# An encoder layer on eight cores: the long sequence's tiles and two Fourier transforms run between the matmuls of the down-projection, and all streamed weights share one ring

### Which function is being tuned?

```python
def mixer_block(h, pos, ...):
    z = rms_norm(h, norm_g) @ w_in                    # q 512 | k 128 | v 128 | u 512 | g 2048
    q, k = rope_partial(q, pos), rope_partial(k, pos)
    a = window_attention(q, k, v, sink) @ w_attn_out  # band of +-128, 16 meta keys, sink
    f = fourier_mix(u) @ w_fourier                    # real part of fft2 over (sequence, 128 channels)
    gates = sigmoid(g + b_gate)
    return (gates[..., :1024] * a + gates[..., 1024:] * f) @ w_out

h = h + mixer_block(h, ...)
h = h + square(relu(rms_norm(h) @ w_mlp_up)) @ w_mlp_down   # 1024 -> 4096 -> 1024
return rms_norm(h)
```

### What does the change do?

- The long tiles (`SL`) and the transforms FP[1] and FS leave the first block. That holds only the 33 prompt tiles and FP[0].
- The down-projection of a strip has 64 slots of four 512-column matmuls. `beside(st, slot)` puts the steps of a tile in slots behind each other: transposes in its slot, u two slots on, q three, v and k four, the rope's permutation six. A tile with keys has six slots, another one three, in strips 1 to 5. FP[1] is in strip 0, A of FS in strip 6, B and C in strip 7.
- `Wg` and `Wout` are cast to bf16 scratch once and then streamed in each strip; gate, out, up and down weights (8 + 4 + 16 + 16 loads of 512 KB a strip) go through one ring of eight buffers.
- SyncE's queue issues the ring's loads, the long tiles' loads and, for these tiles, the stores of u, the transposed tile and V, in one program order. The down weights are cast in strip 0, behind the front.
- The sink term is read by a broadcast pattern and no longer from a tile.

```diff
+NRING, NCH = 8, 44
-    w_g = din("w_g", [D, 2048])
+    w_g = din("w_g", [8, 128, 2048])
-    w_out = din("w_out", [D, D])
+    w_out = din("w_out", [4, 128, 2048])
+    RTL, RML, RFL = ("tl", banks[4:6]), ("ml", banks[6:8]), ("fl", banks[4:8])
+    begin = {}
+    st_, s_ = 1, 4
+    for i in range(SL.N):
+        if s_ > (55 if i in SL.ki else 58):
+            st_, s_ = st_ + 1, 4
+        begin[i] = (st_, s_)
+        SL.par[i] = st_ % 2
+        s_ += 6 if i in SL.ki else 3
+    for (F, kind, st, a, b) in ((FP[1], "A", 0, 3, 27), (FP[1], "B", 0, 36, 60), (FS, "A", 6, 4, 57), (FS, "B", 7, 3, 41),
+                                (FS, "C", 7, 44, 63)):
+        m0, m1 = F.first(kind), F.last(kind) + 1
+        for m in range(m0, m1):
+            f_begin[(F.tag, m)] = (st, a + (b - a) * (m - m0) // (m1 - m0))
+    def behind(st, slot):
+
+        return st * NCH + 28 + slot // 4 + NRING + 1
+    for i in range(SL.N):
+        if i >= 3:
+            st, s = begin[i - 3]
+            load_at.setdefault(behind(st, s - 2), []).append(("x", i, 0))
...
+            def beside(st, slot):
+
+                for i in tiles_at(st, slot):
+                    pe_transposed(e, SL, i)
+                for i in tiles_at(st, slot - 6):
+                    pe_permuted(e, SL, i)
+                for i in tiles_at(st, slot - 2):
+                    pe_product_u(e, SL, i)
+                for i in tiles_at(st, slot - 3):
+                    pe_product_q(e, SL, i)
+                for i in tiles_at(st, slot - 4):
+                    pe_product_vk(e, SL, i)
+                for (F, m) in f_at(st, slot):
+                    pe_fourier(e, F, m, RFL)
...
+                                ins = e.matmul(b.tile[:, :], lhsT=actT[:, i * 4 + f, t * 128:(t + 1) * 128],
+                                               rhs=w[:, f, :], start=(i == 0 and f == 0), stop=(i == 7 and f == 3))
...
+                            beside(st, hf * 32 + i * 4 + t)
...
+            for j in range(NS * NCH):
+                for (what, a, m) in load_at.get(j, []):
+                    if what == "x":
+                        load_tile(a)
+                    elif what == "first":
+                        first_loads(a)
+                    elif what == "xnT":
+                        store_xnT(e, SL, a)
+                    elif what == "u":
+                        store_u(e, SL, a)
+                    elif what == "V":
+                        store_V(e, SL, a)
+                    else:
+                        loads_behind(e, a, m)
+                load_ring(j)
+                st, k = divmod(j, NCH)
+                if k == 7:
+                    if st:
+                        for t in range(4):
+                            e.wait_ge(S_fin.sem, S_fin.after((st - 1) * 4 + t))
+                            e.dma_start(out=y_dst(st - 1, t), in_=xh[:, t, :]).then_inc(S_yo[t].sem, 16)
+                        settled(st - 1)
+                    if st == 8:
+                        load_fT(8)
+                    load_x(st)
```

More of the change, by code:

```diff
@@ new lines, in build_program @@
+    pts_off = A.cur
+    pts = [A.alloc([128, 512], BF16) for _ in range(4)]
+    ptm = A.alloc([128, 512], BF16)
+    q_off = A.cur
+    qT = A.alloc([128, 4, 512], BF16)
+    kT = A.alloc([128, 768], BF16)
+    Vp = A.alloc([128, 6, 192], BF16)
+    assert relu_off + 8 * FW <= A.cur and pts_off + 3 * 4096 <= A.cur
+    x0_off = A.cur
+    xnT0 = A.alloc([128, 4, 8, 128], BF16)
+    pa = A.sub()
+    x1_off = A.cur
+    xnT1 = A.alloc([128, 4, 8, 128], BF16)
+    aT = A.alloc([128, 4, 512], BF16)
@@ L357, in take, with stored, all_stored @@
         return b
[L362 to L376, removed]
+    def stored(e, slot, m):
+        s_ = slot[m % len(slot)]
+        e.wait_ge(s_.sem, s_.after(m // len(slot)))
+    def all_stored(e, slot, n):
+        for m in range(max(0, n - len(slot)), n):
+            stored(e, slot, m)
+    tiles_p = [dict(sq=0, src=meta[:, :], n=128, nu=NMETA, uto=[(s, u_p[s, 0:NMETA, :]) for s in range(2)], kvb=18,
+                    qt=None)]
+    ends = []
     for s in range(2):
@@ L379, in build_program @@
             r0 = NMETA + j * 128
[L380 to L397, removed]
+            tiles_p.append(dict(sq=s, src=xp[s, j * 128:(j + 1) * 128, :], n=128, nu=128,
+                                uto=[(s, u_p[s, r0:r0 + 128, :])], kvb=j, qt=s * 16 + j))
@@ new lines, in build_program @@
+        ends.append(len(tiles_p) - 1)
+    tiles_l = [dict(sq=2, src=xsr[LS - HALO:LS, :], n=128, nu=128, uto=[], kvb=0, qt=None)]
+    for j in range(64):
+        tiles_l.append(dict(sq=2, src=xsr[j * 128:(j + 1) * 128, :], n=128, nu=128,
+                            uto=[(2, u_s[j * 128:(j + 1) * 128, :])], kvb=j + 1 if j < 17 else None,
+                            qt=32 + j if j < 16 else None))
+    keys, rest = tiles_l[0:18], tiles_l[18:65]
+    tiles_l = []
+    for k, t in enumerate(keys):
+        tiles_l += [t] + rest[47 * k // 18:47 * (k + 1) // 18]
@@ L439, in build_program @@
         so_after.append(so_now[k % 8])
-    order_f = [FS, FP[0], FP[1]]
     place = {}
-    i_m = ends[0] + 7
-    for (F, i0, i1) in ((FS, ends[2] + 4, i_m), (FP[0], i_m + 2, N + 2)):
-        where = [(i, q) for i in range(i0, i1) for q in range(4)]
-        slots_f = []
-        for m, s in enumerate(F.steps):
-            if m and s[0] != F.steps[m - 1][0]:
-                slots_f += [None] * (12 if F.long else 8)
-            slots_f.append(m)
-            if s[0] == "B" and s[2] == 4:
-                slots_f.append(None)
-        for k, m in enumerate(slots_f):
-            if m is not None:
-                place.setdefault(where[k * len(where) // len(slots_f)], []).append((F, m))
@@ L457, in build_program @@
-    in_tail = [(FP[1], m) for m in range(len(FP[1].steps))]
+    where = [(i, q) for i in range(ends[0] + 5, N + 2) for q in range(4)]
+    slots_f = []
+    for m, s in enumerate(FP[0].steps):
+        if m and s[0] != FP[0].steps[m - 1][0]:
+            slots_f += [None] * 8
+        slots_f.append(m)
+        if s[0] == "B" and s[2] == 4:
+            slots_f.append(None)
+    for k, m in enumerate(slots_f):
+        if m is not None:
+            place.setdefault(where[k * len(where) // len(slots_f)], []).append((FP[0], m))
@@ new lines, in build_program, with read_by_pe @@
+    for i in range(SL.N):
+        st, s = begin[i]
+        if i in SL.qi:
+            load_at.setdefault(min(behind(st, s + 1), (st + 1) * NCH + 7), []).append(("xnT", i, 0))
+        if i in SL.ui:
+            load_at.setdefault(min(behind(st, s + 2), (st + 1) * NCH + 7), []).append(("u", i, 0))
+        if i in SL.kj:
+            load_at.setdefault(min(behind(st, s + 4), (st + 1) * NCH + 7), []).append(("V", i, 0))
+    def read_by_pe(e, S, i):
+        filled(e, S.key("vk" if i in S.ki else "u", i))
@@ new lines, in pe_transposed, with pe_product_u @@
+    def pe_transposed(e, S, i):
+        n = S.tiles[i]["n"]
+        e.wait_ge(S.S_xn.sem, S.S_xn.after(i))
+        for hf in range(2):
+            b = take(e, S.rt, S.key("T", i, hf))
+            for k in range(4):
+                kt = hf * 4 + k
+                ins = e.matmul(b.tile[:, k * 128:k * 128 + n], lhsT=S.xns[i % len(S.xns)][0:n, kt * 128:(kt + 1) * 128],
+                               rhs=ident[0:n, 0:n], start=True, stop=True)
+            ins.then_inc(b.full, 1)
+    def pe_product_u(e, S, i):
+        nu, xT = S.tiles[i]["nu"], S.xnT(i)
+        for hf in range(2):
+            freed(e, S.key("T", i, hf))
+        if i in S.ui:
+            b = take(e, S.rm, S.key("u", i))
+            for kt in range(8):
+                ins = e.matmul(b.tile[0:nu, :], lhsT=xT[:, kt, 0:nu], rhs=Wu[:, kt, :], start=(kt == 0), stop=(kt == 7))
+            ins.then_inc(b.full, 1)
@@ new lines, in pe_product_q, with pe_product_vk @@
+    def pe_product_q(e, S, i):
+        xT = S.xnT(i)
+        if i in S.qi:
+            b = take(e, S.rm, S.key("q", i))
+            for g in range(4):
+                for kt in range(8):
+                    ins = e.matmul(b.tile[:, g * 128:(g + 1) * 128], lhsT=Wqkv[:, kt, g * 128:(g + 1) * 128],
+                                   rhs=xT[:, kt, :], start=(kt == 0), stop=(kt == 7))
+            ins.then_inc(b.full, 1)
+    def pe_product_vk(e, S, i):
+        n, nu, xT = S.tiles[i]["n"], S.tiles[i]["nu"], S.xnT(i)
+        if i in S.ki:
+            b = take(e, S.rm, S.key("vk", i))
+            for kt in range(8):
+                e.matmul(b.tile[0:n, 0:128], lhsT=xT[:, kt, 0:n], rhs=Wqkv[:, kt, 640:768], start=(kt == 0), stop=(kt == 7))
+            for kt in range(8):
+                ins = e.matmul(b.tile[:, 128:128 + nu], lhsT=Wqkv[:, kt, 512:640], rhs=xT[:, kt, 0:nu],
+                               start=(kt == 0), stop=(kt == 7))
+            ins.then_inc(b.full, 1)
@@ new lines, in pe_permuted @@
+    def pe_permuted(e, S, i):
+        nu = S.tiles[i]["nu"]
+        if i in S.ki:
```

(175 more changed lines are left out.)

1955 lines of the change are left out of this document (963 added, 992 removed).

### What does the profiler show before the change?

How to read it: one execution, slowest core, us unless ns; L and a number is a source line. 1 busy time by engine, 2 the same in 40 slices (tenths; PEclk the granted TensorE clock), 3 DMA queues, 4 the chain that set the end, 5 groups by cost and what they waited for, 6 DMA issues and landing times.

```text
span 3004.0 us, 49460 instructions; the slowest of 8 cores (2990.9 to 3004.0 us)
## 1 busy us (share of the span) xinstructions
PE 2715.7 (90%) x16357; PEld 1347.1 (45%) x16357; DVE 1351.4 (45%) x1906; ACT 1069.0 (36%) x2109; POOL 602.2 (20%) x700
## 2 busy tenths in 40 slices
PE   4777777855679999999999999999999999999998
PEld 3444445533234444444444454444444444444453
DVE  3655544433435263453624446253452634446242
ACT  3656543433323241323414134241432414234131
POOL 2343233522412120111202112120121201112000
PEclk9999887977689999999999999999999999999999
DMA  7676789697893523444343433523444243443423
GB/s 198 208 222 203 232 257 230 161 211 199 159 160 122 165 92 132 134 134 146 109 156 109 139 119 134 174 85 120 147 134 154 99 147 120 137 130 122 159 85 119
DMA packets 162914, 455.14 MB, mean 152 GB/s; under 512 B 34965, under 2 KB 55725, under 8 KB 161907
## 3 DMA queue, kind: packets, MB, share of 16 engines
q1 hardware_dynamic: 142303, 381.14, 39.8%
q0 software_dynamic: 17200, 59.13, 9.6%
q10 hardware_dynamic: 3168, 11.72, 1.0%
HBM read 400.03 MB, written 96.72 MB: 165 GB/s over the span
## 4 chain that ended last, share of the span: by engine, by line
PE 67%; SPq 2%; DVE 1%; issue 1%; ACT 1%; POOL 1%; another core or an unknown queue 0%; DMA 0%; DVEq 0%; ACTq 0%; POOLq 0%
PE ps L1375 22%; PE ps L1361 19%; PE ps L1313 10%; PE ps L1344 3%; PE ps L1327 3%; PE ps L1322 3%; PE ps L1269 2%; SPq L1406 2%; PE ps L1240 1%; PE ps L1296 1%; PE ps L1336 1%; PE ps L1262 1%; DVE xn L1552 1%; ACT junk L1471 0%
## 5 line engine op out<-in xcount | busy, mean ns | idle before, releaser
L1375 PE MATMUL ps<-sb,sb 128*128 128x512 bf16 x3072 | 666.9, 379 | 0.4
L1361 PE MATMUL ps<-sb,sb 128*128 128x512 bf16 x2688 | 610.8, 381 | 7.7 <-DMA sb<-wup_bf 7.7
L1375 PEld LDWEIGHTS ps<-sb,sb 128*128 128x128 bf16 x3072 | 299.7, 98 | 365.6 <-issue 5.9
L1361 PEld LDWEIGHTS ps<-sb,sb 128*128 128x128 bf16 x2688 | 261.5, 98 | 324.9 <-issue 17.8
L1565 DVE TENSOR_TENSOR sb<-ps,sb 128x512 f32<-128x512 f32 x192 | 131.2, 689 | 589.9 <-PE ps L1375 542.3
L1616 DVE TENSOR_TENSOR sb<-sb 128x512 bf16<-128x512 f32 x384 | 264.9, 714 | 288.9 <-ACT sb L1535 286.2
L1535 ACT ACTIVATE sb<-ps 128x512 f32<-128x512 f32 x384 | 225.4, 598 | 402.0 <-PE ps L1361 367.3
L1313 PE MATMUL ps<-sb,sb 128*128 128x512 bf16 x1536 | 348.7, 380 | 0.2 <-issue 0.2
L1636 POOL TENSOR_TENSOR sb<-sb,sb 128x512 bf16<-128x512 bf16 x184 | 210.8, 1165 | 683.7 <-ACT sb L1483 683.6
L1662 POOL TENSOR_TENSOR mT<-sb,sb 128x512 bf16<-128x512 f32 x96 | 121.2, 1263 | 1065.7 <-DVE sb L1599 1065.7
L1471 ACT ACTIVATE xn<-sb 128x1024 bf16<-128x1024 f32 x48 | 50.1, 1045 | 635.9 <-DVE sb L1565 635.9
(11 more groups left out here) (128 smaller groups left out, 2758.3 us busy)
## 6 DMA issues: line engine op xcount, KB each, us to landing
sb<-wup_bf SPq DMA_DIRECT2D x192, 512.0 KB, 3.3
sb<-wdn_bf SPq DMA_DIRECT2D x192, 512.0 KB, 3.3
sb<-xsr SPq DMA_DIRECT2D x81, 512.0 KB, 4.9
sb<-xp SPq DMA_DIRECT2D x64, 512.0 KB, 7.8
yp<-sb SPq DMA_DIRECT2D x32, 512.0 KB, 3.9
xnT_scr<-sb SPq DMA_DIRECT2D x48, 256.0 KB, 6.9
sb<-xnT_scr SPq DMA_DIRECT2D x12, 1024.0 KB, 13.2
us<-u_s SPq DMA_DIRECT2D x19, 432.0 KB
```

The source lines that it names most:

```text
L1361: ins = e.matmul(b.tile[:, :], lhsT=wups[j % 3][:, kt, (f % 2) * 128:(f % 2 + 1) * 128], rhs=xnT[st % 2][:, :, kt, :], start=(kt == 0), st ...
L1375: ins = e.matmul(b.tile[:, :], lhsT=actT[:, i * 4 + f, t * 128:(t + 1) * 128], rhs=wdns[j % 4][:, f, :], start=(i == 0 and f == 0), stop=( ...
```

### How long did it take before?

| what | value |
|---|---|
| time, median of 3 | 3002.41 us |
| span of the profiled execution (slowest core) | 3004.0 us |
| spans of the 8 cores | 2990.9 to 3004.0 us |
| mean granted TensorE clock, both dies | 0.958, 0.957 |
| TensorE matmul busy | 2715.7 us (90%), 16357 matmuls |
| VectorE, ScalarE, GpSimd busy | 1351.4, 1069.0, 602.2 us |
| DMA | 455.14 MB, mean 152 GB/s |
| TensorE idle on VectorE's normalized tile, before 780 us | 47.3 us |

### Did it help?

Slower: a run takes 3.1% more time than it did.

The change makes the kernel slower: 3092.73 and 3098.8 us against 2996 to 3008 us before, a ratio of 1.0314 with a 95% interval of 1.0276 to 1.0353. (The median of all five runs, 3269.95 us, holds three in which the cores of one die ran at a lower clock; runs of that kind are left out of every time and ratio in this text, and where one of them was profiled the rows are of a core of the other die.) The profiled execution has a span of 3091.2 us, 87 us more than before.

What follows compares the result with a forecast made beforehand. The prediction took TensorE to bound the kernel from about 810 us on. Front 345, stage 3 as before 2229, moved work 285 and stalls 15 summed to 2874 us, range 2810 to 2950.

Steps and rivals of the forecast that it cites:

- TensorE bounds the strips: From about 810 us on TensorE bounds the kernel: busy 795.96 of 800 us at full clock from 1200 to 2000 us.
- each us moved into them costs a us: TensorE work moved from the front into the saturated stage 3 costs its full time there.
- 285 us: TensorE work moved into stage 3: long tiles 211 us, transforms' 512-column matmuls 39 us, small ones an estimated 35 us.
- 345 us to the start of stage 3: Front with 33 prompt tiles and one transform, casts of four weights included: 345 us instead of 775.
- 7 us a tile for half of them and 10 for the rest: Front: some 7 us for half the prompt tiles, 10 for the rest, with the weights' casts pressing on DMA queues.
- 40 us and 33 tiles: Terms written for the front: 40 us of start, then 33 prompt tiles at some 7 or 10 us each.
- I add 15 us: Stage 3 stalls: 15 us, mostly at the eighth strip and for the down weights' cast in strip 0.
- 2229: What stage 3 took before the change, from 775 to 3004 us, carried into the sum: 2229 us.
- The cover of eight ring buffers: Ring of streamed weights in stage 3: eight slots give nearly 30 us of cover for weight loads.
- The strongest way to the other side: Late tile loads stall TensorE 3 us and more for each of 66 tiles, front DMA-bound at 400 us: about 3100 us; slower 0.07.
- The load of the transform's result for strip 8: At the eighth strip the transform result loads only after the strip before ends: most of the 15 us added.

### Why was the prediction wrong?

The main cause of the outcome: the change took TensorE work out of the front but left the DMA work there, in half the time. The casts of streamed weights had cost the kernel before about 55 us (some 2951 us with 30 of its 32 casts left out, 3007 with them); in the changed one they cost 149 us (2944 us with 40 of its 44 left out, 3093 with them). The 94 us between are the size of the whole loss, 87 us in the profiled spans. Of the 149 us 97 are in the front and 51 in the first strip, read on one core (on the same core 51 and 21 before the change); in that strip TensorE stood 49 us for the out-projection's weights, which lay in SBUF before and are now loaded while the down weights are cast. The comparison is not quite even, as before the change 16 loads of gate and output weights, cast on the way into SBUF, stayed in; how much of the 94 us that is was not tried.

A second cause is nearly as large and lies in the strips: waits of the transforms for loads that SyncE began late (55 us less in all when ScalarE's queue issued them) and of each strip's first long tile for VectorE (31 us less when it came six slots later). With these two mended, and the down weights' casts spread out, the kernel took 2968 to 2981 us, 119 us less than the change as it stood and 1.1% less than the kernel before. No run has both the casts left out and these waits mended.

Point by point:

- That TensorE bounds the strips, and that each us moved into them costs a us, was right, and so, nearly, was the size: 285 us were forecast, and by an estimate about 266 were found (307 us of growth in busy time less some 41 for half clock).
- The front was forecast at 345 us to the start of stage 3 and took 395. The step that failed is "7 us a tile for half of them and 10 for the rest": the casts were named as a pressure on the queues, and no price was put on them. (The terms as written, 40 us and 33 tiles, make 320 us; the other 25 us have no term, and the transform is the only work named that lacks one.) With 40 casts left out stage 3 began at 298 us, 47 us under the forecast, and the casts added 97. So two errors of opposite sign stand in this term, and that it missed by 50 us only is luck. The price of a cast could be read before. In the kernel before, from 807 to 1012 us, the software queue carried the down weights' casts, begun at 783 to 797 us, and no other transfer was begun on it:

```profile
q0 software_dynamic: 496, 7.87, 33.2%
```

That is 68 us of all DMA engines for 7.87 MB, the output of 15 casts of 512 KB, so some 4.5 us each; for the 28 casts left in the new front an estimate of 127 us.
- "I add 15 us" for stalls was the term that failed most. Stage 3 took 2696 us, against 2229 + 266 with no stall: 201 us. Of these 128 us are idle time in the down-projections, some 41 us half clock there, and 30 us strip 0 up to its down-projection, in which one wait of 49 us for the out-projection's weights stands (its start was slow before too, with waits of 8.7 and 7.7 us for loads); 12 us are the strip that waits for the transform's result, and the start of stage 3 up to the first gate product was 8 us shorter than before.
- The cover of eight ring buffers, "nearly 30 us", was argued for weights only. It held for them in all strips but strip 0. The transforms have two to four buffers of their own, and their loads stand in the same queue behind ring loads: the waits of the long transform's step B in strip 7 are up to 8.2 us each, 44 us in all. With those loads issued by ScalarE's queue as soon as the buffer was free, 16 us were left, and strips 0, 6 and 7 took 66 us less.
- The strongest way to the other side was seen in outline (tile loads late, front bound by DMA, 3100 us). Its front, 400 us, is right; inside the strips it has the wrong culprit, so that its time is nearly the measured one is luck: the tiles waited for no load. Their one wait, 5 to 7 us a strip, was VectorE and ScalarE being behind when the up-projection ends. With the first tile six slots later 6 of 30 us were left. The load of the transform's result for strip 8 was forecast rightly: 10.6 us of wait.
- The half clock behind a wait was not in the sum. The front before showed it at work (clock 0.84 in a stretch with 13 of 60 us idle). In the strips it came to some 41 us beside 128 us of idle time; where 28 us of waits went from strip 7, the strip took 35 us less.

### What carries over to other kernels?

Moving work between stages moves only the engine time that moves: list for each stage what stays behind (here casts and stores on the DMA queues) and divide it by the new, shorter time. When small dependent steps are put between the matmuls of a stage that runs without gaps, each step with few buffers should have its load begun where the buffer becomes free, not where another stream's program order allows it: this alone was 55 us here. And weights that begin to be streamed must pass whatever DMA work stands at that place: the same 16 casts cost 21 us of a strip with its out-projection's weights resident, and 51 us with them streamed. A row of one line's busy time grows when its matmuls are cut into short groups, at full clock too: judge such a stage by the window of all lines and by its length.

### What did the runs show of the hardware?

- A cast of 1 MB to 0.5 MB through the software queue is dear: from 419 to 560 us the 16 casts of the down weights took 49.6% of 16 engines, so 70 us of all the engines' time, 4.4 us each. In the same stretch the four out-projection loads took a median of 76.7 us to land, against 9.9 us over all strips:

```profile
q0 software_dynamic: 512, 8.39, 49.6%
...
ring<-wout_bf SPq DMA_DIRECT2D x4, 512.0 KB, 76.7
```

By the Trainium skill, page "DMA: Bandwidth & Descriptors", section "Queues, rings and completion order", each DMA engine goes round the queues that it has work for, one packet after another; the trace shows the effect of shared engines, not the order of packets.
- A wait of 6.58 us was followed by 5 us at a clock of 0.50, in which four 512-column matmuls took 1.87 us in place of 1.02.
